# First layer's values computed two heads at a time, tokens on the partitions

**Trace summary.** The page is one execution under the profiler, slowest core; times in us unless marked ns, Lnnn a source line. Parts: engine busy times, 40 slices in busy tenths (PEclk is TensorE's granted clock), DMA queues, the critical chain, the costliest instruction groups (busy, mean ns, idle before and its releaser), DMA issues.

```text
span 365.7 us, 6159 instructions; the slowest of 8 cores (363.3 to 365.7 us)
## 1 busy us (share of the span) xinstructions
PE 351.7 (96%) x2042; PEld 290.9 (80%) x2042; DVE 254.0 (69%) x484; ACT 201.2 (55%) x318; POOL 9.3 (3%) x17
## 2 busy tenths in 40 slices
PE   6999999999999999999999999999999989999893
PEld 5788798987888888888888988898787765578672
DVE  1698479786885785577659557877459557798623
ACT  3793747537726725462654348274365338675922
POOL 2100300000000000000000000000000010000000
PEclk9699999999999999999999999999999999999999
DMA  6995183201311310131122013122307999930001
GB/s 136 342 328 193 50 196 121 95 23 59 115 59 58 117 57 2 57 115 60 57 86 89 2 58 117 57 87 87 116 3 228 326 335 289 347 142 2 0 2 57
DMA packets 12014, 42.72 MB, mean 117 GB/s; under 512 B 1248, under 2 KB 1520, under 8 KB 11856
## 3 DMA queue, kind: packets, MB, share of 16 engines
q1 hardware_dynamic: 11232, 39.35, 32.6%
q0 software_dynamic: 752, 2.99, 3.2%
HBM read 41.81 MB, written 0.52 MB: 116 GB/s over the span
## 4 chain that ended last, share of the span: by engine, by line
PE 89%; ACT 3%; DVE 3%; issue 2%; DMA 2%; DVEq 0%; SPq 0%; ACTq 0%
PE ps L457 17%; PE ps L459 16%; PE ps L458 16%; PE ps L481 7%; PE ps L568 7%; PE ps L514 4%; PE ps L742 4%; PE ps L482 3%; PE ps L532 2%; DMA x_raw<-x_t 2%; PE ps L504 2%; PE ps L468 2%; PE ps L778 1%; PE ps L542 1%; PE ps L830 1%
## 5 line engine op out<-in xcount | busy, mean ns | idle before, releaser
L457 PE MATMUL ps<-h,w_hi 128*128 128x512 f32 x224 | 89.9, 401 | 0.0
L459 PE MATMUL ps<-h,w_lo 128*128 128x512 f32 x224 | 87.5, 391 | 0.0
L458 PE MATMUL ps<-h,w_hi 128*128 128x512 f32 x224 | 87.2, 389 | 0.0
L459 PEld LDWEIGHTS ps<-h,w_lo 128*128 128x128 f32 x224 | 42.0, 188 | 9.1
L457 PEld LDWEIGHTS ps<-h,w_hi 128*128 128x128 f32 x224 | 42.1, 188 | 8.5 <-issue 0.2
L458 PEld LDWEIGHTS ps<-h,w_hi 128*128 128x128 f32 x224 | 42.1, 188 | 8.2 <-issue 0.2
L1252 DVE TENSOR_TENSOR w_lo<-raw,w_hi 128x1024 fp32r<-128x1024 f32 x33 | 39.8, 1220 | 2.2 <-ACT w_hi L914 2.0
L481 PE MATMUL ps<-h,w_hi 128*128 128x384 f32 x128 | 38.7, 369 | 0.2 <-issue 0.2
L914 ACT CAST w_hi<-raw 128x1024 fp32r<-128x1024 f32 x34 | 35.1, 1038 | 1.5 <-PE ps L459 1.5
L482 PE MATMUL ps<-h,w_lo 128*128 128x192 f32 x128 | 32.1, 251 | 0.0
L1351 DVE TENSOR_TENSOR fs<-ps,rstd 128x1024 f32<-128x1024 f32 x8 | 9.8, 1224 | 23.8 <-PE ps L459 19.6
(11 more groups left out here) (263 smaller groups left out, 644.9 us busy)
## 6 DMA issues: line engine op xcount, KB each, us to landing
raw<-weights SPq DMA_DIRECT2D x38, 512.0 KB, 4.2
w_q<-weights SPq DMA_DIRECT2D x4, 1024.0 KB, 11.7
x_raw<-x_t SPq DMA_DIRECT2D x7, 512.0 KB, 11.8
raw<-weights SPq DMA_DIRECT2D x1, 2048.0 KB, 11.4
w_gate_late<-weights SPq DMA_DIRECT2D x1, 2048.0 KB, 23.3
w_out<-weights SPq DMA_DIRECT2D x1, 2048.0 KB, 28.8
w_q<-weights SPq DMA_DIRECT2D x1, 2048.0 KB, 14.8
raw<-weights SPq DMA_DIRECT2D x1, 1024.0 KB, 15.1
```

Source lines behind the costliest of these rows:

```text
L457: pe.matmul(dst, w[0], v[0], start=start, stop=False)
L458: pe.matmul(dst, w[0], v[1], start=False, stop=False)
L459: return pe.matmul(dst, w[1], v[0], start=False, stop=stop)
```

**Timings so far.**

- time, median of 3 runs: 370.31 us (369.81 to 370.65)
- the profiled execution's own time: 367.36 us
- its span, slowest core (all cores): 365.7 us (363.3 to 365.7)
- granted TensorE clock, mean of each core: 0.988 to 0.998
- busy: TensorE, VectorE, ScalarE, GpSimd: 96%, 69%, 55%, 3%
- chain that ended last: 89% TensorE, 3% ScalarE, 3% VectorE, 2% DMA

**Computes.**

```python
def hgrn2_mixer(h, w_in, lower_bound, gn_gain, w_out):
    proj = h @ w_in
    q_raw, f_raw, i_raw, gate = jnp.split(proj, 4, axis=-1)
...
    q = jax.nn.silu(to_heads(q_raw))
    f_pre = to_heads(f_raw)
    v = to_heads(i_raw)
    log_f = jnp.logaddexp(jnp.log(lb), jnp.log1p(-lb) + jax.nn.log_sigmoid(f_pre))
    k = (1.0 - lb) * jax.nn.sigmoid(-f_pre)
    b = jnp.cumsum(log_f, axis=3)
...
    scores = jnp.where(causal, scores, 0.0)
    o_intra = jnp.einsum('bhnisc,bhncv->bhnisv', scores, v)
    k_dec = k * jnp.exp(b_last[:, :, :, None, :] - b)
    u = jnp.einsum('bhncd,bhncv->bhndv', k_dec, v)
...
    o = o_inter + o_intra
    o = o * lax.rsqrt(jnp.mean(o * o, axis=-1, keepdims=True) + RMS_EPS)
    return (o * jax.nn.silu(gate)) @ w_out

def reference(x, ...):
    for layer in range(DEPTH):
        h = rmsnorm(x, norm_pre[layer])
        y = hgrn2_mixer(...) if layer % 2 == 0 else swa_sink_mixer(...)
        x = x + rmsnorm(y, norm_post[layer])
```

**Change tried.** The values of two heads (a pair, 256 weight columns) are computed together with `h` standing (128 tokens at a time) and the weights moving, so they come out with tokens on the partitions. VectorE's scaling and the eight transposes per head go. One set of eight transposes turns `rstd` once, and ScalarE copies each tile of values out of PSUM with a scale from it. One `i` block now holds half of the model rows for both heads of a pair. The heads go by pairs: gates, queries and gate path of head `a`, then of `b`, then the pair's values, with the previous pair's scores, states and outputs between. The low part of block `g` of head 0 moves from GpSimd to VectorE. The lists of all engines are ordered anew, the tail too.

```diff
-A_ORDER = ([("f", 0), ("i", 0), ("f", 1), ("q", 0), ("g", 0), ("i", 1), ("q", 1), ("g", 1)]
-           + [(kind, h) for h in range(2, HEADS - 1) for kind in "fiqg"]
-           + [(kind, HEADS - 1) for kind in "qgfi"])
+A_ORDER = [("f", 0), ("f", 1), ("i", 0), ("i", 1), ("q", 0), ("g", 0), ("q", 1), ("g", 1)]
+for first in range(2, HEADS, 2):
+    A_ORDER += [(kind, h) for h in (first, first + 1) for kind in "fqg"] + [("i", first), ("i", first + 1)]
...
+    def local_ps(i):
+
+        return ps[:, 2 + i, :]
+
+    def value_tile_ps(t):
+
+        return ps[:, 4 + t // 2 % 2, t % 2 * PAIR:(t % 2 + 1) * PAIR]
+
+    def key_turn_ps(p):
+
+        return proj[0] if p == HEADS - 2 else turn_ps
+
     score_ps = ps[:, 6, 0:LOC + 2 * CHUNK]
...
-            def turn_values(p):
-                if p == 0:
-                    pe.wait_ge(S.f_taken, 2)
-                pe.wait_ge(S.v_taken, p + 1)
-                if p:
-                    pe.wait_ge(S.k_tok_ready, p)
-                turn(turn_ps, v_dim, TILES).then_inc(S.v_turned, 1)
+            def value_tile(j, t):
+
+                blocks = (BLK["i", 2 * j], BLK["i", 2 * j + 1])
+                if j and t in (0, 2):
+                    pe.wait_ge(S.k_tok_ready, 2 * j)
+                if t in (4, 6):
+                    pe.wait_ge(S.v_tok_ready, TILES * j + t - 2)
+                tokens = slice(t * P, (t + 1) * P)
+                for k in range(KB):
+                    n = blocks[k // 4]
+                    if t == 0 and k % 4 == 0:
+                        pe.wait_ge(*low_ready(n))
+                    last = three_pass(value_tile_ps(t), (h[:, 0, k, tokens], h[:, 1, k, tokens]),
+                                      part(value_rows(n), ALL, k % 4), k == 0, k == KB - 1)
+                    if t == TILES - 1 and k % 4 == 3:
+                        last.then_inc(S.block_used, 1)
+                if t % 2 and t < TILES - 1:
+                    last.then_inc(S.v_tiles_done, 1)
+
+            def value_tiles(j, tiles):
+                for t in tiles:
+                    value_tile(j, t)
...
             def turn_keys(p):
                 pe.wait_ge(S.k_decayed, p + 1)
-                pe.wait_ge(S.v_tok_ready, p + 1)
+                if p == HEADS - 2:
+                    pe.wait_ge(S.f_taken, HEADS)
+                else:
+                    pe.wait_ge(S.v_tok_ready, TILES * (p // 2 + 1))
                 for t in range(PRE_TILES):
                     n = min(P, PRE - t * P)
-                    last = pe.transpose(turn_ps[0:n, t * P:(t + 1) * P], fs[:, p % 2, t * P:t * P + n], ident[:])
...
+            def head_values(p):
+
+                return v_tok[:, :, p % 2 * P:(p % 2 + 1) * P]
...
@@ -570,101 +599,80 @@
                             if k == KB - 1 and w_part and half:
                                 last.then_inc(S.block_used, 1)

-            pe.wait_ge(*low_ready(BLK["f", 1]))
-            project_all(BLK["f", 1], turn_ps, 0, range(4))
+            pe.wait_ge(S.consts_loaded, 16)
+            value_tiles(0, range(0, 2))

             pe.wait_ge(S.x_summed, KB - 1)
             for half in range(2):
                 last = pe.matmul(ps[:, 6 + half, :], ones[:], acc[:, half * HALF:(half + 1) * HALF],
                                  start=True, stop=True)
             last.then_inc(S.x_mean, 1)
-            project_all(BLK["f", 1], turn_ps, 0, range(4, KB))
...
-            def values(hd, half):
-                if half:
-                    pe.wait_ge(*low_ready(BLK["i", hd]))
-                else:
-                    pe.wait_ge(S.g_taken, hd + (hd == last_head))
-                last = project_all(BLK["i", hd], proj[1], half)
-                if half == 0:
-                    last.then_inc(S.block_used, 1)
-
+            value_tiles(0, range(4, TILES))
             queries(0)
             gates(0)
-            values(1, 1)
-            turn_values(0)
-            values(1, 0)
-            turn_keys(0)
             queries(1)
-            local_scores(0)
-            prefix_state(0)
             gates(1)
-            head_output(0)
-            for hd in range(2, last_head):
-                forget(hd, 1)
-                if hd == 2:
-                    head_mean(0)
-                turn_values(hd - 1)
-                forget(hd, 0)
-                turn_keys(hd - 1)
-                values(hd, 1)
-                prefix_state(hd - 1)
-                local_scores(hd - 1)
-                values(hd, 0)
-                head_output(hd - 1)
-                queries(hd)
-                head_mean(hd - 1)
-                gates(hd)
-            queries(last_head)
-            turn_values(last_head - 1)
-            gates(last_head)
-            turn_keys(last_head - 1)
-            forget(last_head, 1)
-            local_scores(last_head - 1)
-            prefix_state(last_head - 1)
-            pe.wait_ge(S.q_taken, HEADS)
-            project_all(BLK["f", last_head], proj[0], 0, range(2))
-            head_output(last_head - 1)
-            project_all(BLK["f", last_head], proj[0], 0, range(2, KB)).then_inc(S.block_used, 1)
-            head_mean(last_head - 1)
-            values(last_head, 1)
-            values(last_head, 0)
+            for a in range(2, HEADS, 2):
+                b, j = a + 1, a // 2
+                forget(a, 1)
+                turn_keys(a - 2)
+                forget(a, 0)
+                local_scores(a - 2)
+                prefix_state(a - 2)
+                queries(a)
+                gates(a)
+                head_output(a - 2)
+                forget(b, 1)
+                head_mean(a - 2)
+                turn_keys(a - 1)
+                forget(b, 0)
+                local_scores(a - 1)
+                prefix_state(a - 1)
+                queries(b)
+                gates(b)
+                head_output(a - 1)
+                value_tiles(j, range(0, 2))
+                head_mean(a - 1)
+                value_tiles(j, range(2, 4))
+                if b == last_head:
+                    turn_keys(a)
+                    local_scores(a)
+                value_tiles(j, range(4, TILES))


...
-            def values_by_token(p):
-                act.wait_ge(S.v_turned, p + 1)
-                if p:
-                    act.wait_ge(S.o_done, p)
-                a.copy(v_tok[:].rearrange("p t d -> p (t d)"), turn_ps).then_inc(S.v_tok_ready, 1)
+            def rstd_by_token():
+                act.wait_ge(S.rstd_turned, 1)
+                a.copy(rstd_tok[:], rstd_turn_ps.rearrange("p (t c) -> p t c", c=P)[:, :, 0]).then_inc(S.rstd_tok_ready, 1)
+
+            def values_by_token(j, tiles):
+                if j == 0:
+                    act.wait_ge(S.rstd_tok_ready, 1)
+                else:
+                    act.wait_ge(S.o_done, 2 * j)
+                for t in tiles:
+                    if t < TILES - 2:
+                        act.wait_ge(S.v_tiles_done, (TILES // 2 - 1) * j + t // 2 + 1)
+                    else:
+                        act.wait_ge(S.block_used, used("i", 2 * j + 1))
+                    a.activation(v_tok[:, t], value_tile_ps(t), ACT.Copy, scale=rstd_tok[:, t:t + 1])\
+                        .then_inc(S.v_tok_ready, 1)
...
@@ -1034,81 +1056,77 @@
                 a.activation(qg_sig[:], qg_sig[:], ACT.Exp).then_inc(S.qg_sig_ready, 1)


+            high(BLK["q", 0])
+            gate_logs(0)
+            rstd_by_token()
+            values_by_token(0, range(0, 2))
+            gate_values(0)
             high(BLK["g", 0])
-            high(BLK["i", 1])
-            gate_logs(0)
-            gate_values(0)
+            values_by_token(0, range(2, 4))
+            decays(0)
+            gate_logs(1)
+            values_by_token(0, range(4, 6))
+            gate_values(1)
+            values_by_token(0, range(6, TILES))
             high(BLK["q", 1])
+            high(BLK["g", 1])
...
-            high(BLK["i", 2])
             decays(1)
-            square_output(0)
             silu_log(1)
-            output_rms(0)
-            values_by_token(1)
-            mixed_high(0)
-
-            for hd in range(2, HEADS - 1):
-                p = hd - 1
-                if hd > 2:
-                    silu_log(p)
-                    high(BLK["i", hd])
-                silu_sigmoid(p)
-                high(BLK["q", hd])
-                if hd > 2:
-                    values_by_token(p)
+            silu_sigmoid(1)
+            high(BLK["q", 2])
+
+            for hd in range(2, HEADS, 2):
+                other, j = hd + 1, hd // 2
                 high(BLK["g", hd])
-                keys_by_token(p)
+                high(BLK["f", other])
+                keys_by_token(hd - 2)
                 gate_logs(hd)
                 gate_values(hd)
-                high(BLK["g", hd] + 1)
-                keep_state(p)
-                if hd == 2:
-                    square_output(p)
+                keep_state(hd - 2)
+                high(BLK["q", other])
+                square_output(hd - 2)
```

(185 more changed lines are left out.)

103 lines of the change are left out of this document (29 added, 74 removed).

**Estimate beforehand.** The prediction took TensorE to bound the first layer (96% busy). Its terms +1, +7 and +2 us, less a little for the tail, took 370.3 to about 377 us; it predicted 376 us, range 366 to 383.

**After the run.** The edit cost 8.7% of the run time.

With the change the kernel took 402.23 us (400.55 to 405.08), against 370.06 us for the kernel before: a ratio of 1.087 (95% interval 1.084 to 1.091), 32 us slower. In two runs of the second experiment, and on the chip of the last two, some cores ran for long stretches at a lowered clock whatever the kernel (0.81 in the profile); there only runs or cores without these stretches are compared.

The account below looks back on a forecast made before the run.

Parts of the forecast that it names:

- TensorE's own work: First layer's matmul list: 256-wide value matmuls add 5 to 9 us, turns save 6.1; change -1 to +3 us.
- the turns: Transposes of the values in the first layer: eight times 0.87 us go, less one turn of rstd, saving 6.1 us.
- its sum: Whole kernel: +1, +7 and +2 us, less a little from the tail, taking 370.3 to about 377 us.
- The start: First layer's start: stalls of about 3 us for value copies, 4 for second head's queries, 1 to 2 for forget gates.
- The pairs: Later head pairs: little slack for scores, state and value tiles, some 1 us a pair, +2 us in the sum.
- The tail: End of the kernel: may give back a little time, no size stated, subtracted from the sum.

Follow-up runs that it names:

- the second experiment: Changed kernel with ScalarE's state copy ahead of gate values, and rstd turn, first value copies, head 0's queries, third forget block moved earlier: 392.69 and 392.97 us.
- the last two: Changed kernel with extra matmuls ahead of eight TensorE waits: 405.85 us; changed kernel with early state copy and looser TensorE order in each pair's second half: 393.26 us.

**Why the prediction had the direction and missed the size.**

The forecast was 376 us, slower by 6, in a range of 366 to 383; the kernel took 402 us, slower by 32.

**TensorE's own work: priced well.** The prediction took 0.12 to 0.125 us for a 256-wide value matmul, 5 to 9 us more for 768 of them, and 6.1 us less for the turns; its sum carried +1 us. They stand 0.12 us apart. Splitting the values of seven heads into 256-wide matmuls in the kernel before cost 4.1 us. Together with the saved turns the change takes 1 to 2 us of work off TensorE, 2 to 3 us less than the sum had.

**The start: the right stalls, one of them too long.** A mean of squares 3 us later, then a stall of about 3 us for the first value copies, 4 us for the second head's queries and 1 to 2 us for the next forget gates were forecast; the stalls add to 8 to 9 us, and the sum carried 7. On the profiled core the mean of squares is 4.5 us later and the stalls are 2.8, 2.0 and 2.2 us, with 1.1 us for a weight block that was not forecast: 8.1 us. That the total fits is in part luck.

**The pairs: wrong, by about four times.** "Some 1 us a pair" was given to scores, state and value tiles, 2 us in the sum. TensorE waited 11.3 us in three pairs for one thing, ScalarE's copy of the state, which stands behind the next head's gate logarithms and gate values in ScalarE's list. How this comes is read from the starts of VectorE's taking of the forget gates, first in the kernel before, then in the kernel after:

```profile
152.44 1.23 DVE L1351 TENSOR_TENSOR fs<-ps,rstd 128x1024 f32<-128x1024 f32 x1 [3.58 <-PE ps L459]
185.56 1.23 DVE L1351 TENSOR_TENSOR fs<-ps,rstd 128x1024 f32<-128x1024 f32 x1 [3.58 <-PE ps L459]
218.69 1.22 DVE L1351 TENSOR_TENSOR fs<-ps,rstd 128x1024 f32<-128x1024 f32 x1 [3.58 <-PE ps L459]
```

```profile
165.80 1.23 DVE L1369 TENSOR_TENSOR fs<-ps,rstd 128x1024 f32<-128x1024 f32 x1 [7.55 <-PE ps L465]
191.15 1.22 DVE L1369 TENSOR_TENSOR fs<-ps,rstd 128x1024 f32<-128x1024 f32 x1
240.06 1.23 DVE L1369 TENSOR_TENSOR fs<-ps,rstd 128x1024 f32<-128x1024 f32 x1 [7.55 <-PE ps L465]
```

Before, a head comes every 33.1 us and VectorE has 3.6 us to spare at that point. After, the second head of a pair comes 25.3 us behind the first, with VectorE not idle at all, and the next pair 48.9 us later. The values, 23 us of TensorE's work for a pair, used to stand between the other projections of each head, where they covered the gate work of VectorE and ScalarE; now they stand together at the end of the pair, where there is little to cover. Two windows of the kernel after, the first from the second head's gate work on, the second in the value tiles and the next forget gates (us; busy PE, PEld, DVE, ACT, POOL; granted clock, DMA share, GB/s), show it:

```profile
125.00:145.00 20.00, 18.66 (x140) 18.24 (x139) 14.24 (x36) 10.05 (x18) 0.00 (x0) 0.91 0.09 28
145.00:165.00 20.00, 20.00 (x128) 18.11 (x127) 2.95 (x3) 4.51 (x8) 0.00 (x0) 1.00 0.25 79
```

VectorE is busy for 14 us of 20 and then for 3. At the output of a head the cover is short by about a microsecond. The rows are ScalarE's copy of the state and TensorE's first matmul behind it, first in the kernel before, then in the kernel after (start us, us, instruction):

```profile
162.24 0.26 ACT L1003 COPY state<-ps 128x128 f32<-128x128 f32 x1
167.22 0.59 PE L542 MATMUL ps<-scores,v_tok 64*128 64x192 f32 x2
```

```profile
174.50 0.24 ACT L1025 COPY state<-ps 128x128 f32<-128x128 f32 x1
175.00 0.56 PE L571 MATMUL ps<-scores,v_tok 64*128 64x192 f32 x2 [1.34 <-ACT state L1025]
```

After, VectorE starts on the gates at 165.80 us, TensorE wants the state 7.9 us later, at 173.66 (175.00 less the wait of 1.34), and ScalarE copies it 8.7 us later, at 174.50. Before, the gates were taken at 152.44, the state copied 9.8 us later, at 162.24, and wanted only 14.8 us later, at 167.22.

When the copy of the state alone was moved ahead of the gate values, the kernel took 390.5 us (1.064 of before), and TensorE waited 5.9 us for the turned keys instead; when in addition TensorE was given value tiles ahead of the second head's output, it waited for the value copies. So no single late instruction explains the waits; the work of the other two engines is squeezed into part of the pair.

**The clock: left out, and over a third of the loss.** The prediction priced a wait at its own length. Here most of them also brought the granted clock to its lower level, 1.2 GHz, for some microseconds afterwards. Windows of 4 us of the kernel after around the first such wait (us, busy, granted clock, DMA share, GB/s):

```profile
94.00:98.00 4.00, 4.00 (x28) 1.00 0.60 229
98.00:102.00 4.00, 1.78 (x12) 0.93 0.00 0
102.00:106.00 4.00, 4.00 (x13) 0.50 0.32 99
106.00:110.00 4.00, 4.00 (x14) 0.72 0.09 36
```

TensorE stands for 2.2 us, and then works for some 6 us at half speed, busy all the while. Summed over windows of 2 us of the profiled core (busy time by the missing share of the clock), the falls behind waits cost 13 us. A stretch at 0.81 near the end adds 2 us, and the kernel before has a dip in its first 20 us that cost it 3 us and that the kernel after lacks, so that 12 us are left between the two. The Trainium skill, on its page "TensorE: Matmul & The Clock Gate", section "HAM oscillation — how this bites in real kernels", describes matmul bursts with waits for DMA of about 3 to 5 us between them, after which the clock is at half. The trace agrees on the drop, with the clock at 0.50, but here a wait of 2.2 us, for ScalarE, was enough. The runs show that the wait is the cause. In the kernel before, the output of five heads was moved ahead of half a value projection, so that TensorE had to wait there for the state copy, with the matmuls unchanged: it took 390.3 us, a ratio of 1.062, with 12.4 us of waiting and 10.1 us of slower matmuls. Extra matmuls put ahead of the waits of the changed kernel cut the falls from 41 to 11 over the eight cores. And the kernel before with its values in 256-wide matmuls and no new wait took 371.7 us, a ratio of 1.012, with the clock at 1.00 in its loop.

**The tail: a gain without a source.** The terms of the sum add to 10 us, which makes 380 us; 377 was reached by "a little that the tail may give back", for which no row was given. It gave nothing back: from the second layer's first turn to the end of the span the kernel before takes 65.3 us (300.39 to 365.7) and the kernel after 68.7 us (331.73 to 400.4), with one wait of 1.5 us more and the stretch at 0.81.

**The main cause, then:** the values of a pair, put together at the end of the pair, no longer cover the gate work of VectorE and ScalarE and leave TensorE idle for 23.1 us more on the profiled core (11.3 us of it for the state copy, 8.1 us at the start of the layer, the rest in small waits and in the second layer), and these waits halve its clock behind them, which costs another 13 us. With the 1 to 2 us that the work itself shrank and the two small terms of the clock, this is the growth of the span by 34.7 us, from 365.7 to 400.4. That the grouping by pairs makes the waits is read from the traces and from the two runs in which the waits moved on; a kernel with values by tokens and the old, even order was not tried, so what the change would be worth without its waits is not measured. TensorE's rows alone would make it a gain of 1 to 2 us.

**What to carry to other kernels.**

On a kernel that is bound by TensorE, an order that bunches its long independent projections can bring waits though the engines have hardly more to do (here VectorE's busy time fell by 10 us and ScalarE's rose by 6). So for each place where TensorE needs another engine's result, put the distance from the last input of that chain to the need beside the chain's length, in the new order. Price waits of one to three microseconds at one and a half times to twice their length, since the clock may fall behind them: here some 20 us of them brought 13 us of slower matmuls, and 12.4 us in the kernel before brought 10.1. And when a wait is removed and the time drops by less than the wait, look for the next one in the same chain before calling it noise.

**What the hardware showed that was not expected.**

- A wait of 1.34 us (the head's output at 127.61 us in the kernel after) was followed by some 3 us at half clock, and one of the same length at 249.26 us by none. Of the six waits for the state on the profiled core five were followed by a fall.
- Near its end the changed kernel runs at a granted clock of 0.81 for 8 to 16 us on every core, which the profiled run of the kernel before does not. That costs 1.5 to 3 us; no run here shows what sets it off.
